# Moving the load of x's second block, the form of the prompts' keys, and GpSimd's clears in a mixed attention kernel

**Profiler page.** How to read it: one execution, slowest core, us unless ns; L and a number is a source line. 1 busy time by engine, 2 the same in 40 slices (tenths; PEclk the granted TensorE clock), 3 DMA queues, 4 the chain that set the end, 5 groups by cost and what they waited for, 6 DMA issues and landing times.

```text
span 317.2 us, 5045 instructions; the slowest of 8 cores (310.7 to 317.2 us)
## 1 busy us (share of the span) xinstructions
PE 229.6 (72%) x1629; PEld 116.7 (37%) x1629; DVE 166.6 (53%) x295; ACT 134.5 (42%) x223; POOL 90.2 (28%) x115
## 2 busy tenths in 40 slices
PE   0033118639998999997987899989898688689820
PEld 0012114306445454543443445345444434354400
DVE  0015051364458233745689687485881616756563
ACT  1123020562555145544671353726646805952411
POOL 8400022000000102433367732813750311430312
PEclk9999999956999999998997999999998959959995
DMA  5999999999940094800290095767809903401403
GB/s 81 211 212 163 138 153 233 158 239 250 192 67 0 0 121 55 124 35 35 23 171 7 35 109 158 81 88 205 129 0 122 143 3 91 176 3 66 177 23 133
DMA packets 26526, 35.00 MB, mean 110 GB/s; under 512 B 4671, under 2 KB 20994, under 8 KB 26500
## 3 DMA queue, kind: packets, MB, share of 16 engines
q0 software_dynamic: 20832, 21.52, 47.2%
q1 hardware_dynamic: 5668, 13.15, 13.0%
HBM read 46.22 MB, written 5.77 MB: 164 GB/s over the span
## 4 chain that ended last, share of the span: by engine, by line
PE 44%; DMA 19%; DVE 14%; issue 8%; ACT 7%; POOL 6%; another core or an unknown queue 1%; DVEq 0%; ACTq 0%; POOLq 0%
PE psb L520 43%; DMA arena<-wlr 13%; DMA arena<-wout 6%; DVE arena L981 3%; PE psb L768 1%; DVE arena L1254 1%; POOL arena L1281 1%; DVE arena L1136 1%; POOL arena L1338 1%; DVE arena L1249 1%; POOL arena L1328 1%; ACT arena L808 1%; POOL arena L1315 1%; ACT arena L886 1%
## 5 line engine op out<-in xcount | busy, mean ns | idle before, releaser
L520 PE MATMUL psb<-arena 128*128 128x512 bf16 (+8 forms) x1373 | 212.3, 311 | 70.6 <-ACT arena L808 23.8
L520 PEld LDWEIGHTS psb<-arena 128*128 128x128 bf16 (+3 forms) x1373 | 101.0, 102 | 175.5 <-issue 108.0
L950 ACT ACTIVATE arena<-psb 128x1024 bf16<-128x1024 f32 x32 | 32.4, 1032 | 19.2 <-PE psb L520 19.1
L768 PE MATMUL psb<-arena 128*128 128x129 bf16 x256 | 21.9, 234 | 4.6 <-ACT arena L950 2.7
L1272 POOL DMA_DIRECT2D arena<-win x6 | 5.4, 914 | 67.3 <-PE psb L520 67.3
L1308 POOL TENSOR_TENSOR arena<-arena 128x512 bf16<-128x512 f32 (+1 forms) x12 | 13.7, 1157 | 26.4 <-DVE arena L1091 26.4
L981 DVE TENSOR_TENSOR arena<-arena 128x512 f32<-128x512 f32 x24 | 14.7, 685 | 11.7 <-ACT arena L817 11.7
L768 PEld LDWEIGHTS psb<-arena 128*128 128x128 bf16 x256 | 16.2, 103 | 12.2 <-issue 12.2
L1328 POOL TENSOR_TENSOR arena<-arena 128x512 f32<-128x512 f32 x12 | 16.1, 1348 | 14.2 <-DVE arena L1110 14.2
L824 ACT ACTIVATE arena<-arena 128x512 bf16<-128x512 f32 x15 | 10.9, 801 | 17.0 <-DVE arena L995 15.6
L975 DVE TENSOR_TENSOR arena<-arena 128x1024 bf16<-128x1024 f32 x3 | 3.7, 1218 | 25.7 <-DMA arena<-xT 25.7
(11 more groups left out here) (108 smaller groups left out, 229.1 us busy)
## 6 DMA issues: line engine op xcount, KB each, us to landing
arena<-win POOLq DMA_DIRECT2D x7, 1024.0 KB, 40.4
arena<-wmod POOLq DMA_DIRECT2D x6, 1024.0 KB, 20.8
arena<-xT POOLq DMA_DIRECT2D x4, 1024.0 KB, 39.6
arena<-xtm SPq DMA_DIRECT2D x6, 512.0 KB, 3.7
arena<-xT SPq DMA_DIRECT2D x2, 1024.0 KB, 15.4
arena<-wout POOLq DMA_DIRECT2D x2, 1024.0 KB, 15.7
yp<-arena SPq DMA_DIRECT2D x4, 512.0 KB, 2.7
ndk<-arena SPq DMA_DIRECT2D x4, 256.0 KB, 2.9
```

Source lines behind the costliest of these rows:

```text
L520: return nc.tensor.matmul(out, lhsT=lhsT, rhs=rhs, start=start, stop=stop)
L768: ins = nc.tensor.matmul(psb(it, qb)[:, m * 129:(m + 1) * 129], lhsT=es_[:, m, i * 256 + qb * 128:i * 256 + (qb + 1) * 128], rhs=vap, star ...
L950: a.activation(out=E[n % 4], in_=psb2(it), func=AF.Exp, scale=SCALE_ATT).then_inc(EV[it][0], 1)
```

**Starting point.**

- time, median of 3 runs: 315.31 us (314.64 to 316.05)
- profiled execution: its own time, and its span on the slowest core: 318.25 us, 317.2 us
- TensorE (PE) busy: 229.6 us, 72%
- VectorE (DVE) busy: 166.6 us, 53%
- ScalarE (ACT) busy: 134.5 us, 42%
- GpSimd (POOL) busy: 90.2 us, 28%
- GpSimd's DMA queue (q0): 21.52 MB, 47.2% of the DMA engines' span
- the other DMA queue of the program (q1, issued by SP): 13.15 MB, 13.0%
- chain that ended last, by engine: PE 44%, DMA 19%, DVE 14%, issue 8%, ACT 7%, POOL 6%

**Task.**

```python
sh, sc, gt = adaln_params(c_ctx, w_mod[l], b_mod[l])          # silu(c) @ w_mod + b_mod, split in three
h = rmsnorm(xp, norm_gain[l]) * (1.0 + sc) + sh
gq, gk, gv, g_f, g_b, dq, dk, dv, gate = project(h, w_in[l], w_gla_alpha[l], b_gla_alpha[l])
o_gla, s_f, s_b = gla_bidirectional(gq, gk, gv, g_f, g_b, zero_state, zero_state)
o_diff = diff_attention(dq, dk, dv, lam)                      # prompts: no rotary
xp = xp + gt * merge_heads(o_gla, o_diff, gate, gla_head_gain[l], diff_head_gain[l], lam_init, w_out[l])
new_k.append(dk)                                              # the prompts' keys are an output
...
dq = apply_axial_rope(dq, rope_tables)                        # samples, with their own modulation
dk = apply_axial_rope(dk, rope_tables)
k_all = jnp.concatenate([cache_diff_k[:, l], dk], axis=1)
o_diff = diff_attention(dq, k_all, v_all, lam)
```

**Change tried.** Block 1 of x is loaded on SP's queue once the second piece of the modulation's weights has landed, ahead of the third and fourth in time; its squares, sum, root and product stand ahead of "md 3" in the list, and its "h" right behind the first. SP's queue starts with block 0 of x and also takes block 2, after the first block's "h" and the 512 columns of v's weights. The constants come in three pieces, the identity first. The prompts' keys are computed transposed, by heads (`fm` in place of `tm`), so that the item "tk", which transposed them, goes; the output is transposed on the host. GpSimd's three clears of `attm` move from the first "gc" to the item ("dq", 0). The first fill of ones moves from GpSimd to VectorE.

```diff
-    o += [("sq", 0), ("st", 0), ("rs", 0), ("xn", 0)] + [("md", nb) for nb in range(4)] + [("mt",), ("h", 0)]
+    o += [("sq", 0), ("st", 0), ("rs", 0), ("xn", 0)] + [("md", nb) for nb in range(3)]
+    o += [("sq", 1), ("st", 1), ("rs", 1), ("xn", 1), ("md", 3), ("mt",), ("h", 0), ("h", 1)]
...
-    late = {("ab", 1): [("sq", 1)], ("ab", 3): [("st", 1), ("rs", 1), ("xn", 1), ("h", 1)],
-            ("gv", 1): [("sq", 2)], ("gv", 3): [("st", 2), ("rs", 2), ("xn", 2)], ("gv", 5): [("h", 2)]}
+    late = {("gv", 1): [("sq", 2)], ("gv", 3): [("st", 2), ("rs", 2), ("xn", 2)], ("gv", 5): [("h", 2)]}
...
-        main.append([("dp", h), ("rr", "k", h, 0), ("rr", "k", h, 1)] + ([("tk", h - 1)] if h else []))
-    main.append([("tk", 3)])
+        main.append([("dp", h), ("rr", "k", h, 0), ("rr", "k", h, 1)])
...
-                elif k in ("dq", "dk"):
+                elif k in ("dq", "dk", "dp"):
                     wb, s, v = wslot(("win", 1056 if k == "dq" else 1568))
                     P.wait_ge(s, v)
-                    fm(it, wb, it[1] * 128, OWN if k == "dq" else SAMPLE)
+                    fm(it, wb, it[1] * 128, {"dq": OWN, "dk": SAMPLE, "dp": PROMPTS}[k])
...
-                elif k == "tk":
-                    P.wait_ge(*EV[("dp", it[1])])
-                    for h in range(4):
-                        ins = mm(psb(it)[:, h * 128:(h + 1) * 128], dkb[it[1] % 2][:, h * 128:(h + 1) * 128], ident, True, True)
-                    ins.then_inc(MM[it][0], 1)
...
-                    if T >= 2:
-                        V.wait_ge(*MM[("tk", T - 2)])
-                    v.tensor_copy(out=dkb[T % 2], in_=ps)
+                    h_done(V, 2)
+                    v.tensor_copy(out=dkT[:, T, 0:512], in_=ps)
...
-            p.memset(onesb, 1.0).then_inc(sem("onesb"), 1)
             for nb in range(4):
                 wview = wmod_d[:, nb * 512:(nb + 1) * 512].rearrange("(k p) n -> p k n", p=128)
                 p.dma_start(out=wmb[nb], in_=wview).then_inc(sem("d_wm%d" % nb), 16)
             p.dma_start(out=wAB[:, :, 0:512], in_=win_d[:, 0:512].rearrange("(k p) n -> p k n", p=128)).then_inc(sem("d_wAB"), 16)
             p.dma_start(out=wAB[:, :, 512:544], in_=wlr_d.rearrange("p (k n) -> p k n", k=8)).then_inc(sem("d_wAB"), 16)
-            p.dma_start(out=constb, in_=const_d).then_inc(sem("d_const"), 16)
-            load_x(1)
+            p.dma_start(out=constb[:, C_ID:C_ID + 128], in_=const_d[:, C_ID:C_ID + 128]).then_inc(sem("d_id"), 16)
             load_weights(0)
-            p.dma_start(out=maskb, in_=mask_d).then_inc(sem("d_maskb"), 16)
...
-            h_done(G_, 0)
-            load_x(2)
...
+                if it == ("dq", 0):
+                    first_weights_done(G_)
+                    for i in range(3):
+                        p.memset(attm[i], 0.0).then_inc(sem("attm0"), 1)
...
-                    if n == 1:
-                        first_weights_done(G_)
-                        for i in range(3):
-                            p.memset(attm[i], 0.0).then_inc(sem("attm0"), 1)
...
+            load_x(0)
             q.dma_start(out=cvT, in_=cvT_d).then_inc(sem("d_small"), 16)
...
-            S_.wait_ge(sem("d_wAB"), 32)
+            S_.wait_ge(sem("d_wm1"), 16)
+            load_x(1)
+
+            h_done(S_, 0)
+            S_.wait_ge(*wslot(WJOBS[0])[1:])
+            load_x(2)
```

More of the change, by code:

```diff
@@ L172, in evacuator @@
         return "A"
-    if k in ("ab", "gv", "gq", "tr", "tk", "dp"):
+    if k in ("ab", "gv", "gq", "tr", "dp"):
         return "A" if it[1] % 2 else "D"
     return "D"
-NBANKS = {"st": 1, "mr": 1, "md": 1, "gq": 1, "ab": 1, "tr": 1, "lr": 1, "gv": 1, "dq": 2, "rr": 1, "gb": 1, "dk": 2, "dp": 1, "tk": 1,
+NBANKS = {"st": 1, "mr": 1, "md": 1, "gq": 1, "ab": 1, "tr": 1, "lr": 1, "gv": 1, "dq": 2, "rr": 1, "gb": 1, "dk": 2, "dp": 1,
           "dv": 1, "G": 1, "gz": 1, "gw": 1, "gc": 1, "gd": 1, "od": 1, "gA": 2, "oA": 2, "ga": 2, "go": 2, "ot": 1, "qk": 2, "av": 2, "op": 2}
@@ L417, in build_program @@
         rt2 = [t.take([128, 512], F32) for _ in range(2)]
-        dkb = [t.take([128, 512], BF16) for _ in range(2)]
+        t = again(z7, 22 * 1024)
         ostage = [t.take([128, 512], F32) for _ in range(2)]
@@ L463, in build_program @@
         SAMPLE = [(512, 512), (1024, 512)]
+        PROMPTS = [(0, 512)]
         xT_v = xT_d.rearrange("k p t -> p k t")
@@ L494, in gla_buffers_free @@
             e.wait_ge(*MM[last("rr")])
-            e.wait_ge(*MM[last("tk")])
         def first_weights_done(e):
@@ L574, in pe @@
                 elif k == "tr":
-                    P.wait_ge(sem("d_const"), 16)
+                    P.wait_ge(sem("d_id"), 16)
                     P.wait_ge(*EV[("ab", it[1])])
@@ L586, in pe @@
                     ins.then_inc(MM[it][0], 1)
-                elif k in ("gv", "dp", "dv", "G"):
-                    c0 = {"gv": 512, "dp": 1568, "dv": 2080}.get(k) or 2592 + it[1] * 512
+                elif k in ("gv", "dv", "G"):
+                    c0 = {"gv": 512, "dv": 2080}.get(k) or 2592 + it[1] * 512
                     wb, s, v = wslot(("win", c0))
@@ L591, in pe @@
                     tm(it, wb, 0, 512, it[-1])
-                elif k in ("dq", "dk"):
+                elif k in ("dq", "dk", "dp"):
                     wb, s, v = wslot(("win", 1056 if k == "dq" else 1568))
                     P.wait_ge(s, v)
-                    fm(it, wb, it[1] * 128, OWN if k == "dq" else SAMPLE)
+                    fm(it, wb, it[1] * 128, {"dq": OWN, "dk": SAMPLE, "dp": PROMPTS}[k])
                 elif k == "rr":
+                    P.wait_ge(sem("d_const"), 32)
                     _, kind, h, ri = it
@@ L737, in pe @@
                     if ci < 2:
-                        P.wait_ge(*EV[("tk", 2 * ci)])
-                        P.wait_ge(*EV[("tk", 2 * ci + 1)])
+                        P.wait_ge(*EV[("dp", h)])
                         P.wait_ge(sem("dqp"), 4)
@@ L866, in act @@
                     if k == "dp":
-                        if T >= 2:
-                            A.wait_ge(*MM[("tk", T - 2)])
-                        ins = a.copy(out=dkb[T % 2], in_=ps)
+                        h_done(A, 2)
+                        ins = a.copy(out=dkT[:, T, 0:512], in_=ps)
                     else:
@@ L877, in act @@
                     ins.then_inc(EV[it][0], 1)
[L878 to L882, removed]
                 elif k == "G":
@@ L963, in dve @@
             v = nc.vector
+            v.memset(onesb, 1.0).then_inc(sem("onesb"), 1)
             v.memset(epsb, EPS).then_inc(sem("epsb"), 1)
@@ L1101, in dve @@
                     v.tensor_copy(out=ostage[n % 2], in_=ps).then_inc(EV[it][0], 1)
[L1102 to L1105, removed]
                 elif k == "G":
@@ L1272, in load_weights @@
                 p.dma_start(out=buf, in_=src[:, c0:c0 + 512].rearrange("(k p) n -> p k n", p=128)).then_inc(s, 16)
-            def load_x(b):
-                for hf in range(2):
-                    p.dma_start(out=xu[b][:, hf * 4:(hf + 1) * 4, :], in_=xT_v[:, hf * 4:(hf + 1) * 4, b * 512:(b + 1) * 512]).then_inc(sem("d_x%d%d" % (b, hf)), 16)
-            p.memset(onesb, 1.0).then_inc(sem("onesb"), 1)
             for nb in range(4):
@@ L1283, in pool @@
             p.dma_start(out=wAB[:, :, 512:544], in_=wlr_d.rearrange("p (k n) -> p k n", k=8)).then_inc(sem("d_wAB"), 16)
-            p.dma_start(out=constb, in_=const_d).then_inc(sem("d_const"), 16)
-            load_x(1)
+            p.dma_start(out=constb[:, C_ID:C_ID + 128], in_=const_d[:, C_ID:C_ID + 128]).then_inc(sem("d_id"), 16)
             load_weights(0)
-            p.dma_start(out=maskb, in_=mask_d).then_inc(sem("d_maskb"), 16)
             p.dma_start(out=wal, in_=wal_d).then_inc(sem("d_wal"), 16)
             p.dma_start(out=walo, in_=walo_d).then_inc(sem("d_wal"), 16)
-            h_done(G_, 0)
-            load_x(2)
+            p.dma_start(out=constb[:, 0:C_ID], in_=const_d[:, 0:C_ID]).then_inc(sem("d_const"), 16)
+            p.dma_start(out=constb[:, C_R:], in_=const_d[:, C_R:]).then_inc(sem("d_const"), 16)
+            p.dma_start(out=maskb, in_=mask_d).then_inc(sem("d_maskb"), 16)
             load_weights(1)
@@ L1297, in pool @@
                 k = it[0]
-                if k == "rr":
+                if it == ("dq", 0):
+                    first_weights_done(G_)
+                    for i in range(3):
+                        p.memset(attm[i], 0.0).then_inc(sem("attm0"), 1)
+                elif k == "rr":
                     _, kind, h, ri = it
@@ L1366, in sp, with load_x @@
             q = nc.sync
+            def load_x(b):
+                for hf in range(2):
+                    q.dma_start(out=xu[b][:, hf * 4:(hf + 1) * 4, :], in_=xT_v[:, hf * 4:(hf + 1) * 4, b * 512:(b + 1) * 512]).then_inc(sem("d_x%d%d" % (b, hf)), 16)
+            load_x(0)
             q.dma_start(out=cvT, in_=cvT_d).then_inc(sem("d_small"), 16)
@@ L1369, in sp @@
```

(7 more changed lines are left out.)

**Forecast.** Up to about 80 us the kernel was taken as bound by its loads, the rest by TensorE. Gains of 4 (start), 2.7 (clears) and 1.5 us (keys), about 8 us, gave 307.0 us, range 302.5 to 312.5.

**Outcome.** Run time went down by 2.7%.

The kernel takes 307.09 us after the change (305.51 to 309.63, 4 runs), against 315.68 us before (314.64 to 316.45). The ratio is 0.9725, 95% interval 0.9675 to 0.9774: 8.6 us, or 2.7%, are gained. The profiled execution took 307.41 us; its slowest core spans 306.4 us.

A forecast was written before the change was run, and what follows sets the result against it.

The forecast's parts named there:

- the start: First 65 us: projection's weights land some 8 us later, block 0 starts about 57.5, block 1's work about 4 us earlier.
- GpSimd's clears: Later chain, through GpSimd's clears of 2.73 us: making them earlier gives about 2.7 us.
- the prompts' keys: Later chain, through VectorE's two key copies (0.68 and 0.61 us) that hold TensorE up: without the transposes, 1.5 us gained.
- The clock gives 2 us: After the idle stretch before block 1's work: a granted clock that does not drop may give 2 us more.
- block 2 takes as much back: Loads: block 2 of x, sharing the engines with further weights, may take back as much as the clock's 2 us.
- The way to the slower side: Shared DMA engines land block 1 past 55 us, TensorE starts at 66, end 318 us; slower by over 0.5%: 0.09.

**Why the prediction was right in its sum, and wrong in two of its terms.**

The forecast was 307.0 us, with 4 us from the start, 2.7 us from GpSimd's clears and 1.5 us from the prompts' keys; measured were 307.09 us against 315.68 us. The main cause of the gain is the new order of the first 65 us: alone it took the kernel to 310.98 us, 4.6 us less than before. Most of the rest came from the prompts' keys. That the sum came out within 0.1 us is luck: the clears brought some 2 us less than forecast and the keys some 2 us more.

- **The start: right.** The forecast had the projection's weights land 8 us later, block 0 start at 57.5 us and block 1 follow without a gap, 4 us ahead of before. On core 3 block 0 starts at 56.80 us instead of 48.57, and TensorE then works for 34 us without a gap. With the first 65 us of the change alone the kernel gained 4.6 us, or 4.0 us by the mean of the eight cores' spans. Inside the term two sizes were off and cancelled: in a kernel with the same loads, where TensorE waits for the weights alone, they land 5.4 us later by the mean of the cores and not 8, and block 1's root ahead of the modulation costs 2.8 us more and not 1. The early load alone does not give the gain: with it, but with block 1's root left at its old place in the list, the kernel took 314.06 us, 7.0 us more than the change, because TensorE then paid for the later weights and still waited for the root. The root must be done in the time in which TensorE waits for the weights. Nor did the start need the other queue: with block 1 on the weights' own queue, between their pieces, TensorE started 4 us earlier still on core 3, yet the kernel took 308.32 us.
- **The clock gives 2 us, block 2 takes as much back: not measured by themselves.** The clock still dropped on five of the eight cores, only earlier. Before, TensorE on core 3 worked without a wait from 70.44 us on at a granted clock of 0.50, and 12 matmuls are recorded from 72 to 74 us, against 20 from 76 to 78 us at 1.00. After, block 0 begins at 0.50 on those five, but there ScalarE's modulation (nine operations, 6.45 us from 55.84 us on core 3) hands over the data step by step: from 58 to 62 us core 3 at 0.50 recorded 12 matmuls, and core 4 at 1.00, which had begun 0.5 us later, 14. So the low clock seems to cost less at its new place. Block 2 did take something back: TensorE waits for it on three of the eight cores, 0.9, 1.4 and 2.1 us, where no core waited before. With block 1 on the weights' queue, where TensorE starts earlier, it waits 4.29 us for block 2 on core 3.
- **GpSimd's clears, 2.7 us: wrong.** The step that failed: "Clears made earlier give about 2.7 us", read from their duration on the chain that ended last. With the clears alone put back the kernel took 307.25 us, 0.2 us more than the change (0.7 us by the mean of the cores' spans). VectorE was adding the incoming states for 2.83 us in the same time, and its mask product (the mask on the linear attention's first scores) started 0.5 to 0.6 us after the last of them, with the clears early or late. Early clears also let GpSimd's next product run beside a VectorE product ahead of these sums, which then took 1.64 us instead of 0.68 us on five of the eight cores. TensorE's waits there were 5.1 us with the clears late and 4.7 us with them early: most of the wait only changed its releaser. The chain shows the one path that ended last, not how close the next one is.
- **The prompts' keys, 1.5 us: right in its mechanism, mis-sized.** Measured were 3.7 us, between two kernels that both have the new start and the late clears and differ by the keys alone (310.98 and 307.25 us), or 4.0 us by the mean of the cores' spans. Transposes put back into the whole change cost 5.0 us by the time and 4.4 us by the mean span. The trace accounts for some 4.3 us: 2.8 us of TensorE's waits for copies (2.0 for VectorE, 0.8 for ScalarE) and about 1.5 us of its own work on 16 transposes. The forecast went by the two copies' rows, 0.68 and 0.61 us, and left out the rest of the wait and TensorE's own products. Both copies are still made after the change; what fell away is that transposes waited for them.
- **The way to the slower side**, with block 1 landing past 55 us, did not come about: ScalarE starts on its second half at 45.6 us.

What stays open is whether any order of the linear attention's first products would make the clears' 2.7 us count. Moving VectorE's sums later removed the wait for the mask product, but opened longer ones, and the kernel took 310.09 us.

**What to carry to other kernels.**

When a kernel begins bound by loads, something has to be waited for; put ahead of the weights the data that the other engines can prepare meanwhile, and put that preparation into the waiting time in every engine's order as well, or the early load costs more than it gives. An operation on the chain that ended last is worth its length only if nothing else ends close behind: look at what the other engines do in the same microseconds before counting it. For work that falls away, count the wait of the bounding engine and that engine's own instructions, not the rows of the copies.

**What the runs showed of the hardware.**

GpSimd and VectorE held each other up. VectorE's product of two f32 operands (L1130) took 0.68 us where GpSimd was clearing memory beside it, in the kernel with the clears put back. On core 1 of the change it took 1.64 us, overlapping a GpSimd product, which itself took 1.61 instead of 1.16 us:

```profile
152.36 1.16 DVE L1112 TENSOR_TENSOR arena<-arena 128x512 bf16<-128x512 bf16 x1
152.93 1.61 POOL L1300 TENSOR_TENSOR arena<-arena 128x512 bf16<-128x512 bf16 x1
153.44 1.64 DVE L1130 TENSOR_TENSOR arena<-arena 128x512 f32<-128x512 f32 x1
```

GpSimd's product ended about 1.0 us after VectorE's earlier one (153.52 to 154.54), and VectorE's ended 0.54 us after GpSimd's (155.08): they look like turns, one after the other. The Trainium skill, page "SBUF — State Buffer", section "SBUF: two separate sides", calls the port pair of these engines an exclusive lock that one instruction holds to its end; the trace agrees, with 1.64 us against 0.68 us. The clears, which read nothing, did not slow VectorE in this way.

After TensorE's 4.29 us of idle time in the kernel with block 1 on GpSimd's queue, 40 matmuls took 11.34 us. On core 0 of the change, after an idle time of 1.41 us, the same stretch of 39 recorded matmuls took 8.42 us:

```profile
83.71 8.42 PE L519 MATMUL psb<-arena 128*128 128x512 bf16 x39 [1.41 <-ACT arena L802]
```

In the window from 82 to 86 us (columns: length, TensorE busy, matmuls, granted clock, DMA share, GB/s) the former shows

```profile
82.00:86.00 4.00, 3.63 (x9) 0.50 0.86 140
```

and core 0 of the change

```profile
82.00:86.00 4.00, 2.59 (x13) 1.00 0.87 158
```

On core 7 of the change, after an idle time of 2.12 us, 40 matmuls took 10.11 us, with 0.66 from 83 to 86 us and 0.83 from 86 to 90 us. The wait of 4.29 us thus cost about 3 us more than its own length, in matmuls at the lower clock.
